# A hybrid encoder layer on one core: the small triangular inverse issued as 64x64 products on the diagonal quarters of TensorE

## The chip, the cores and the metric

The kernel runs on one core of one Trainium2 chip. The metric is the device time of one execution in microseconds (us), lower is better.

## The reference

One layer of an encoder on `x` of shape (1, 256, 2048), all in float32: a modulation of the stream from a vector `c`, one input projection, four groups of mixers side by side, an output projection with a layer norm, and a gated MLP with a second layer norm. The change touches one of the mixers, RWKV-7 time mixing, with 8 heads of 64 channels over 256 time steps:

```
def step(state, inp):
    r_t, w_t, k_t, v_t, a_t, b_t = inp
    sa = jnp.einsum('bhvk,bhk->bhv', state, a_t)
    state = (state * w_t[:, :, None, :] + sa[..., None] * b_t[:, :, None, :]
             + v_t[..., None] * k_t[:, :, None, :])
    return state, jnp.einsum('bhvk,bhk->bhv', state, r_t)
```

## The kernel before, in words

The kernel does not step through time. It cuts the 256 steps into two chunks of 128 and turns the recurrence inside a chunk into a 128x128 triangular system, of which it needs the inverse. With 8 heads and 2 chunks that makes 16 inverses. A unit `u` is a pair of heads; four inverses (2 heads x 2 chunks, index `p`) are worked on together, so there are `UNITS = 4` units, one after the other.

The inverse is built by doubling over `LEVELS = 6` levels. `DI` holds the inverse of the diagonal blocks found so far (`DT` is its transpose), `LT` the transposed triangular matrix, each as four 128x128 matrices side by side (512 columns). At level `l` the blocks grow from 2^l to 2^(l+1) rows, by two stages on TensorE and what follows each:

- stage `ld{l}` (PE, L1544 to L1554): four products of `LT` and `DI` into the PSUM bank `M[2]`; for l > 1 also four transposes of `DI` into `M[1]` (L1552). VectorE then masks `M[2]` with the pattern of the level into `XI` (L992), and ScalarE copies `M[1]` to `DT` (L616).
- stage `dx{l}` (PE, L1555 to L1564): four products of `DT` and `XI` into `M[0]`; VectorE adds them to `DI` (L1000). The last level multiplies the other way round into `M[1]` and adds to `DT` (L1003).

At levels 1 to 5 the blocks after the step have at most 64 rows, so `DI`, `DT` and `XI` are zero outside the two diagonal 64x64 quarters; level 6 joins the two quarters.

All matrix products go through the helper `mm` (L1390, the instruction has line L1391), so the trace shows them all under L1391, told apart by their tiles: `M<-DI,LT` is stage `ld`, `M<-XI,DT` stage `dx`, `M<-CFT,DI` on L1552 the transposes. One float32 product is two records in the trace, each a weight load (LDWEIGHTS, shown on the row PEld) and a MATMUL; a transpose is one record. Four products of a stage are therefore 8 records.

These stages are laid by hand between the products of the input projection. The projection streams the weight `w_in` in pieces `n`; each piece has two halves (`w_in_half`, L1441), in this stretch mostly 12 MATMULs of 256 columns each into the banks `G` (`G<-HHI,WHI` and its two companions, the splitting of float32 into high and low parts). The order on every engine is "one half of a piece, then one stage", through the table `RW` (L63) and `rw_stage` (L115):

```
RW = ["turn", "gram"] + [f"{s}{l}" for l in range(1, LEVELS + 1) for s in ("ld", "dx")] + \
     ["gram2", "rhs0", "sa0", "state", "rhs1", "sa1", "y1"]
```

VectorE does in a `dx` half one accumulation of the modulation (`ACC`, L829) ahead of the addition to `DI`, and in an `ld` half the splitting of the next weight piece (`WLO`, L809) behind the masking into `XI`. TensorE waits for VectorE by the semaphore `rw_dve` and VectorE for TensorE by `rw_pe`.

Some other stages use only 64 partitions of both operands (one head's rows): `gram`, `gram2` (`M<-AR,KH`), the indexer (`M<-BK,BQI`, L1615) and the attention scores (`M<-CK,CQ`). They are rows "64*128" in the trace: 64 rows and 128 columns of the array. `rows[0]` and `rows[1]` (L1488) are partitions 0 to 63 and 64 to 127.

Of the kernel before, what the change touches and what calls it, by code (L numbers as in the profile page):

```python
# [11 lines left out]
D, T, P = 2048, 256, 128  # L12
# [41 lines left out]
LEVELS = 6  # L54
# [108 lines left out]
def step(names, name, u):  # L163

    return u * len(names) + names.index(name) + 1


def encoder_layer(nc, x, c, w_mod, b_mod, w_in, rwkv_mu, rwkv_w0, rwkv_w2, rwkv_a0, rwkv_a2, rwkv_g2,
# [7 lines left out]
    def sb(name, shape, off_kb, dt=f32):  # L176
        return nc.alloc_sbuf_tensor_at(name, shape, dt, offset=base + int(off_kb * 1024))
# [29 lines left out]
    LT, DI, DT = sb("LT", [P, 4, P], 154.25), sb("DI", [P, 4, P], 156.25), sb("DT", [P, 4, P], 158.25)  # L207
    XI, ET = sb("XI", [P, 4, P], 160.25), sb("ET", [P, 4, P], 162.25)
# [56 lines left out]
    with ExitStack() as ctx:  # L265
# [4 lines left out]
        M = [ctx.enter_context(nc.psum_tensor(f"M{i}", [P, 512], f32)) for i in range(4)]  # L270
# [60 lines left out]
        def out_pair(b):  # L331
            return G[2 * (b % 2)], G[2 * (b % 2) + 1]
# [1056 lines left out]
        def _(pe):  # L1389
            def mm(out_, l, r, start=False, stop=False):  # L1390
                return pe.matmul(out_, l, r, start=start, stop=stop, skip_group_check=True)  # L1391
# [34 lines left out]
            for r in range(8):  # L1426
                if r >= 4:
                    pe.wait_ge(xt_act, r - 3)
                for q in range(4):
                    kt, t = 2 * r + q // 2, q % 2  # L1430
                    ins = pe.transpose(G[r % 4][:, q * P:(q + 1) * P], X0[:, t, kt * P:(kt + 1) * P], IDENT)
# [56 lines left out]
            rows = [slice(0, 64), slice(64, 128)]  # L1488
# [21 lines left out]
            def rwkv(u, stage):  # L1510
                def after_dve(name):
                    pe.wait_ge(rw_dve, step(RW_DVE, name, u))

                def after_act(name):
                    pe.wait_ge(rw_act, step(RW_ACT, name, u))

                def prob(h, i):
                    return 2 * h + i

                cu = slice(u * P, (u + 1) * P)  # L1520
                if stage == "turn":
                    pe.wait_ge(prep_dve, 2 * u + 2)
                    if u:
                        pe.wait_ge(rw_act, step(RW_ACT, "y1", u - 1))
                    else:
                        pe.wait_ge(gates, 2)
                    for q, src in enumerate((BH, KH)):
                        for i in range(2):
                            pe.transpose(M[2][:, (2 * q + i) * P:(2 * q + i + 1) * P], src[:, i * P:(i + 1) * P], IDENT)
                    for i in range(2):  # L1530
                        pe.transpose(M[3][:, i * P:(i + 1) * P], PA[:, 8 + u, i * P:(i + 1) * P], IDENT)
                    for i in range(2):

                        ins = mm(M[3][:, 256 + 2 * i:258 + 2 * i], RK[:, i * P:(i + 1) * P], HEADS2[:, 0:128:64],
                                 start=True, stop=True)
                elif stage == "gram":
                    after_act("turned")
                    after_dve("ar")
                    for h in range(2):
                        for i in range(2):  # L1540
                            bh = BH[rows[h], i * P:(i + 1) * P]
                            mm(M[h][:, i * T:(i + 1) * T], bh, AR[rows[h], i, :, :], start=i == 0, stop=True)
                            ins = mm(M[2 + h][:, i * P:(i + 1) * P], AR[rows[h], i, 0, :], bh, start=i == 0, stop=True)
                elif stage.startswith("ld"):  # L1544
                    l = int(stage[2:])
                    after_dve("inv0" if l == 1 else f"d{l - 1}")
                    for p in range(4):
                        ins = mm(M[2][:, p * P:(p + 1) * P], LT[:, p, :], DI[:, p, :], start=True, stop=True)
                    if l > 1:
                        ins.then_inc(rw_pe, 1)  # L1550
                        for p in range(4):
                            ins = pe.transpose(M[1][:, p * P:(p + 1) * P], DI[:, p, :], IDENT)  # L1552
                        ins.then_inc(rw_flip, 1)
                        return  # L1554
                elif stage.startswith("dx"):  # L1555
                    l = int(stage[2:])
                    after_dve(f"x{l}")
                    if l > 1:
                        after_act(f"dt{l}")
                    for p in range(4):  # L1560
                        if l < LEVELS:
                            ins = mm(M[0][:, p * P:(p + 1) * P], DT[:, p, :], XI[:, p, :], start=True, stop=True)
                        else:
                            ins = mm(M[1][:, p * P:(p + 1) * P], XI[:, p, :], DT[:, p, :], start=True, stop=True)  # L1564
                elif stage == "gram2":
                    after_dve(f"d{LEVELS}")
                    for h in range(2):
                        for i in range(2):
                            ins = mm(M[h][:, i * T:(i + 1) * T], KH[rows[h], i * P:(i + 1) * P], AR[rows[h], i, :, :],
                                     start=i == 0, stop=True)  # L1570
                elif stage == "rhs0":
                    after_dve("gf")
                    for h in range(2):
                        ins = mm(M[2][:, h * 64:h * 64 + 64], GTR[:, prob(h, 0), :],
                                 VTA[:, 0, u * P + h * 64:u * P + h * 64 + 64], start=True, stop=True)
                elif stage == "sa0":
                    after_act("rhs0")
                    for h in range(2):
                        ins = mm(M[3][:, h * 64:h * 64 + 64], DT[:, prob(h, 0), :], RH[:, h * 64:h * 64 + 64],
                                 start=True, stop=True)  # L1580
                elif stage == "state":
                    after_act("sa0")
                    for h in range(2):
                        hc = slice(h * 64, h * 64 + 64)
                        mm(M[0][:, hc], ET[:, prob(h, 0), :], SA[:, hc], start=True)
                        mm(M[0][:, hc], FTR[:, prob(h, 0), :], VTA[:, 0, u * P + h * 64:u * P + h * 64 + 64], stop=True)
                    mm(M[1][:, 0:P], TB[:, 0, 0, :], SA[:, :], start=True)
                    ins = mm(M[1][:, 0:P], TB[:, 1, 0, :], VTA[:, 0, cu], stop=True)
                elif stage == "rhs1":
                    after_dve("state")  # L1590
                    for h in range(2):
                        mm(M[2 + h][:, 0:64], AR[rows[h], 1, 0, :], MST[rows[h], :], start=True)
                        ins = mm(M[2 + h][:, 0:64], GTR[:, prob(h, 1), :],
                                 VTA[:, 1, u * P + h * 64:u * P + h * 64 + 64], stop=True)
                elif stage == "sa1":
                    after_act("rhs1")
                    for h in range(2):
                        ins = mm(M[0][:, h * 64:h * 64 + 64], DT[:, prob(h, 1), :], RH[:, h * 64:h * 64 + 64],
                                 start=True, stop=True)
                elif stage == "y1":  # L1600
                    after_act("sa1")
                    for h in range(2):
                        hc = slice(h * 64, h * 64 + 64)
                        mm(M[2 + h][:, 0:64], AR[rows[h], 1, 1, :], MST[rows[h], :], start=True)
                        mm(M[2 + h][:, 0:64], ET[:, prob(h, 1), :], SA[:, hc])
                        ins = mm(M[2 + h][:, 0:64], FTR[:, prob(h, 1), :],
                                 VTA[:, 1, u * P + h * 64:u * P + h * 64 + 64], stop=True)
                ins.then_inc(rw_pe, 1)
# [88 lines left out]
            for n in range(N0_OUT):  # L1697
                if n <= FIRST_CHUNKS and n % GROUP_CHUNKS == 0:
                    first_parts((n // GROUP_CHUNKS,))
                for half in range(2):  # L1700
                    w_in_half(n, half)
                    if (n, half) == (DONE_AT[5], 0):
                        pe.wait_ge(vw_act, 1)
                        for t in range(2):
                            ins = pe.transpose(G[3][:, 256 + t * P:256 + t * P + 68], VWT[0:68, t * P:(t + 1) * P],
                                               IDENT[0:68, 0:68])
# [71 lines left out]
            for r in range(8):  # L1778
# [3 lines left out]
                for q in range(4):  # L1782
                    kt, t = 2 * r + q // 2, q % 2
                    ins = pe.transpose(M[r % 4][:, q * P:(q + 1) * P], X1[:, t, kt * P:(kt + 1) * P], IDENT)
# [26 lines left out]
            with pe.Fori(0, N_DOWN_BLOCKS // 2) as i:  # L1811
                for bb in range(2):
                    pe.wait_ge(evac[bb], i * 2 + EV2[bb])
                    for j in range(CH_DOWN):
# [4 lines left out]
                        for kk in range(2):  # L1819
                            kt = 2 * j + kk  # L1820
                            ins = tm(n % RING, kk, kt, out_pair(bb), kt == 0, kt == FT - 1, FHI, FLO)
# [63 lines left out]
```

## Time and profile before

| | us |
|---|---|
| median of 3 runs | 1447.34 |
| lowest and highest run | 1444.68, 1455.34 |
| the profiled execution, whole | 1452.93 |
| its span, first to last instruction | 1450.9 |

The profile describes one execution, 5.6 us above the median. Busy times of engines add up instructions; for PE a MATMUL record lasts from its start until its result is out, and records overlap, so the pace of a stream is read from the starts of successive records and not from their durations. A row of the timeline with "x8" has merged eight records: its first number is the start of the first, its second the time from there to the end of the last.

### The profile page before, as it was taken

Reading aid. Unit: us, or ns where it says so; the run is one execution under the profiler, and the core shown is the slowest. Engines: PE = TensorE matmul, PEld = TensorE weight load, DVE = VectorE, ACT = ScalarE, POOL = GpSimd, SP = SyncE. Lnnn points to the kernel's source line nnn. Section 1 sums busy time; section 2 is a strip of 40 time slices with the busy share of each in tenths; the row PEclk is TensorE's granted clock in tenths of the full one; section 3 lists DMA queues with packets and bytes.
Section 4 is the critical chain, followed back from the end, with each engine's and each line's share of the span. In section 5 each row is a group of like instructions: output and inputs, shape, how many; then the busy total and the mean of one; then the engine's idle time right before and its main releaser. Section 6 shows DMA issues by size and latency. Waiting matters only on the chain.

```text
span 1450.9 us, 23180 instructions
## 1 busy us (share of the span) xinstructions
PE 1359.1 (94%) x8897; PEld 1234.7 (85%) x8897; DVE 977.9 (67%) x1275; ACT 538.0 (37%) x765; POOL 157.2 (11%) x221
## 2 busy tenths in 40 slices
PE   1989799999999999898999999999999999999994
PEld 1778789989787777788999999999999998888883
DVE  5776887787779866568877777555555555545545
ACT  1000433343333425434444344534443444343341
POOL 4332111100001101001710100000000000000001
PEclk9888989999999989999999999999999999999997
DMA  9999875655557644752577867544556546755551
GB/s 356 385 384 376 297 255 176 218 182 194 175 174 276 228 164 176 289 195 94 190 258 265 304 236 268 175 158 161 188 159 203 181 166 207 256 190 195 180 203 58
DMA packets 142818, 319.01 MB, mean 220 GB/s; under 512 B 12110, under 2 KB 19616, under 8 KB 141728
## 3 DMA queue, kind: packets, MB, share of 16 engines
q1 hardware_dynamic: 114528, 213.23, 43.8%
q0 software_dynamic: 28224, 104.87, 20.4%
q8 instruction: 45, 0.74, 0.2%
q14 instruction: 21, 0.17, 0.0%
HBM read 315.97 MB, written 2.10 MB: 219 GB/s over the span
## 4 chain that ended last, share of the span: by engine, by line
PE 74%; DVE 13%; DMA 8%; issue 2%; ACT 2%; POOL 0%; DVEq 0%; ACTq 0%; SPq 0%; POOLq 0%
PE G L1391 65%; PE M L1391 9%; DMA MODA<-in_w_mod_dram 5%; DVE ACC L829 4%; DMA RAW<-in_w_in_dram 2%; DVE WLO L809 2%; DMA RAW<-in_w_out_dram 1%; ACT WHI L514 1%; PE M L1552 0%; DVE X L1375 0%; DVE X L1384 0%; DVE SM L1118 0%; PE M L1654 0%; DVE SC L1106 0%; DVE X L1382 0%
## 5 line engine op out<-in xcount | busy, mean ns | idle before, releaser
L1391 PE MATMUL G<-HHI,WHI 128*128 128x256 f32 (+1 forms) x1744 | 504.4, 289 | 0.0
L1391 PE MATMUL G<-HLO,WHI 128*128 128x256 f32 (+1 forms) x1744 | 496.3, 285 | 0.0
L1391 PE MATMUL G<-HHI,WLO 128*128 128x256 f32 (+1 forms) x1744 | 496.2, 285 | 0.0
L1391 PEld LDWEIGHTS G<-HHI,WHI 128*128 128x128 f32 (+1 forms) x1744 | 336.7, 193 | 4.3 <-issue 3.7
L1391 PEld LDWEIGHTS G<-HLO,WHI 128*128 128x128 f32 (+1 forms) x1744 | 336.9, 193 | 0.5 <-issue 0.5
L809 DVE TENSOR_TENSOR WLO<-RAW,WHI 128x1024 fp32r<-128x1024 f32 x182 | 221.0, 1222 | 171.8 <-ACT WHI L514 168.8
L1391 PEld LDWEIGHTS G<-HHI,WLO 128*128 128x128 f32 (+1 forms) x1744 | 336.5, 193 | 0.0
L814 DVE TENSOR_TENSOR WLO<-RAW,WHI 128x1024 fp32r<-128x1024 f32 x174 | 217.6, 1270 | 143.9 <-ACT WHI L520 143.6
L514 ACT ACTIVATE WHI<-RAW 128x1024 fp32r<-128x1024 f32 x182 | 191.9, 1059 | 213.1 <-PE G L1391 171.4
L520 ACT ACTIVATE WHI<-RAW 128x1024 fp32r<-128x1024 f32 x174 | 179.9, 1054 | 191.8 <-PE G L1391 146.7
L829 DVE SCALAR_TENSOR_TENSOR ACC<-MODR,SM,ACC 128x1024 f32<-128x1024 f32 x118 | 150.7, 1277 | 17.9 <-DMA MODR<-in_w_mod_dram 15.5
L1391 PE MATMUL G<-WHI,FHI 128*128 128x512 f32 x352 | 136.9, 389 | 0.0
L1391 PE MATMUL G<-WLO,FHI 128*128 128x512 f32 x352 | 136.9, 389 | 0.0
L1391 PE MATMUL G<-WHI,FLO 128*128 128x512 f32 x352 | 136.9, 389 | 0.0
L1391 PE MATMUL G<-WHI,HHI 128*128 128x512 f32 x224 | 94.1, 420 | 4.1 <-DVE WLO L809 4.1
L1391 PE MATMUL G<-WHI,HLO 128*128 128x512 f32 x224 | 90.0, 402 | 0.0
L1391 PE MATMUL G<-WLO,HHI 128*128 128x512 f32 x224 | 89.6, 400 | 0.0
L454 POOL DMA_DIRECT2D MODR<-in_w_mod_dram x96 | 50.8, 529 | 357.9 <-DVE ACC L829 333.5
L1391 PEld LDWEIGHTS G<-WLO,FHI 128*128 128x128 f32 x352 | 66.1, 188 | 13.8
L1391 PEld LDWEIGHTS G<-WHI,FHI 128*128 128x128 f32 x352 | 66.1, 188 | 13.7
L1391 PEld LDWEIGHTS G<-WHI,FLO 128*128 128x128 f32 x352 | 66.1, 188 | 13.6
L1391 PE MATMUL G<-XT,RAW 128*128 128x256 f32 x256 | 66.2, 423 | 6.3 <-DVE XT L868 4.6
(275 smaller groups left out, 1430.9 us busy)
## 6 DMA issues: line engine op xcount, KB each, us to landing
RAW<-in_w_up_dram SPq DMA_DIRECT2D x176, 512.0 KB, 4.5
MODR<-in_w_mod_dram POOLq DMA_DIRECT2D x160, 512.0 KB, 5.6
RAW<-in_w_in_dram SPq DMA_DIRECT2D x88, 512.0 KB, 5.5
RAW<-in_w_down_dram SPq DMA_DIRECT2D x88, 512.0 KB, 4.3
MODA<-in_w_mod_dram POOLq DMA_DIRECT2D x32, 512.0 KB, 13.8
RAW<-in_w_out_dram SPq DMA_DIRECT2D x32, 512.0 KB, 4.5
X<-in_x_dram SPq DMA_DIRECT2D x2, 1024.0 KB, 9.3
XR<-in_x_dram POOLq DMA_DIRECT2D x2, 1024.0 KB, 6.6
```

Of the source, the lines that this page charges most:

```text
L454: pool.dma_start(MODR[:, t % RING, :], wm[:, t, ds(m * MOD_W, MOD_W)])\
L514: act.activation(WHI[:, s, :, :], RAW[:, s, :, :], ACT.Copy).then_inc(hi_done, 1)
L520: act.activation(WHI[:, s, :, :], RAW[:, s, :, :], ACT.Copy).then_inc(hi_done, 1)
L809: dve.tensor_tensor(WLO[:, s, :, :], RAW[:, s, :, :], WHI[:, s, :, :].bitcast(f32), ALU.subtract).then_inc(lo_done, 1)
L814: dve.tensor_tensor(WLO[:, s, :, :], RAW[:, s, :, :], WHI[:, s, :, :].bitcast(f32), ALU.subtract).then_inc(lo_done, 1)
L829: ins = dve.scalar_tensor_tensor(a, w, ck, a, ALU.mult, ALU.add)
L1391: return pe.matmul(out_, l, r, start=start, stop=stop, skip_group_check=True)
```

## The change

At levels 1 to 5 each 128x128 product becomes two products with weights of 64 rows and 64 columns: for k = 0 and 1, the quarter `w[r, p, r]` (r = the partitions of `rows[k]`) is multiplied with the 64 rows `x[r, p, :]`, all 128 columns of them, into the 64 partitions `r` of the same bank and columns as before. Level 6, the transposes, the waits, the banks and the semaphores' counts stay.

```diff
+                def product(bank, w, x, p, l):
+
+                    if l == LEVELS:
+                        return mm(bank[:, p * P:(p + 1) * P], w[:, p, :], x[:, p, :], start=True, stop=True)
+                    for k in range(2):
+                        r = rows[k]
+                        ins = mm(bank[r, p * P:(p + 1) * P], w[r, p, r], x[r, p, :], start=True, stop=True)
+                    return ins
...
                     for p in range(4):
-                        ins = mm(M[2][:, p * P:(p + 1) * P], LT[:, p, :], DI[:, p, :], start=True, stop=True)
+                        ins = product(M[2], LT, DI, p, l)
...
                         if l < LEVELS:
-                            ins = mm(M[0][:, p * P:(p + 1) * P], DT[:, p, :], XI[:, p, :], start=True, stop=True)
+                            ins = product(M[0], DT, XI, p, l)
```

The order of the instructions on PE around one `ld` stage, before (`M<-DI,LT` is the stage's products, the size is partitions x columns of the moving operand, "x4" are four in a row):

```order
L1391 MATMUL G<-HLO,WHI 128x256
L1391 MATMUL G<-HHI,WLO 128x256
L1391 MATMUL M<-DI,LT 128x128 x4
L1552 MATMUL M<-CFT,DI 128x128 x4
L1391 MATMUL G<-HHI,WHI 128x256
```

and of the changed kernel at the same place:

```order
L1391 MATMUL G<-HLO,WHI 128x256
L1391 MATMUL G<-HHI,WLO 128x256
L1391 MATMUL M<-DI,LT 64x128 x8
L1561 MATMUL M<-CFT,DI 128x128 x4
L1391 MATMUL G<-HHI,WHI 128x256
```

Nothing has moved; four products on 128 partitions have become eight on 64, between neighbours that use all 128 rows. The same at a `dx` stage of PE, before:

```order
L1391 MATMUL G<-HLO,WHI 128x256
L1391 MATMUL G<-HHI,WLO 128x256
L1391 MATMUL M<-XI,DT 128x128 x4
L1391 MATMUL G<-HHI,WHI 128x256
L1391 MATMUL G<-HLO,WHI 128x256
```

and changed:

```order
L1391 MATMUL G<-HLO,WHI 128x256
L1391 MATMUL G<-HHI,WLO 128x256
L1391 MATMUL M<-XI,DT 64x128 x8
L1391 MATMUL G<-HHI,WHI 128x256
L1391 MATMUL G<-HLO,WHI 128x256
```

Here too the projection's MATMULs stand directly on both sides. No other engine's order changes.

## Rows read from the trace of the kernel before

**Rows 1.** The page: busy time by engine, and the chain that ended last

```profile
PE 1359.1 (94%) x8897; PEld 1234.7 (85%) x8897; DVE 977.9 (67%) x1275; ACT 538.0 (37%) x765; POOL 157.2 (11%) x221
...
PE 74%; DVE 13%; DMA 8%; issue 2%; ACT 2%; POOL 0%; DVEq 0%; ACTq 0%; SPq 0%; POOLq 0%
```

**Rows 2.** Windows: two levels, then all four units; busy, granted clock, DMA

```profile
210.50:215.59 5.09, 5.09 (x47) 5.09 (x46) 3.20 (x5) 1.54 (x2) 0.05 (x1) 1.00 0.46 146
215.59:220.68 5.09, 5.09 (x47) 5.09 (x46) 3.71 (x5) 1.55 (x2) 0.52 (x2) 1.00 0.47 142
205.00:412.00 207.00, 198.60 (x1522) 184.90 (x1521) 162.25 (x266) 70.11 (x148) 21.67 (x41) 0.99 0.59 189
```

**Rows 3.** Waits of PE for others, 205 to 412 us: total, times, longest

```profile
PE M L1391 <- DVE DI L982: 2.9, 4, 1.0
...
PE M L1391 <- DVE DI L1000: 1.2, 4, 0.4
```

**Rows 4.** Groups of PE by form: count, busy, mean ns, idle before

```profile
L1391 PE MATMUL M<-DI,LT 128*128 128x128 f32 x192 | 26.3, 280 | 4.1 <-DVE DI L982 2.9 <-DVE DI L1000 1.2
L1391 PE MATMUL M<-XI,DT 128*128 128x128 f32 x160 | 21.5, 277 | 0.0
```

**Rows 5.** Timeline of PE: a dx and an ld stage among the projection

```profile
214.57 0.28 PE L1391 MATMUL G<-HHI,WLO 128*128 128x256 f32 x1
214.69 1.06 PE L1391 MATMUL M<-XI,DT 128*128 128x128 f32 x8
215.50 0.36 PE L1391 MATMUL G<-HHI,WHI 128*128 128x256 f32 x1
215.71 0.28 PE L1391 MATMUL G<-HLO,WHI 128*128 128x256 f32 x1
...
217.91 0.60 PE L1552 MATMUL M<-CFT,DI 128*128 128x128 f32 x4
```

**Rows 6.** Timeline: what VectorE does in one level

```profile
216.18 0.68 DVE L1000 TENSOR_TENSOR DI<-M,DI 128x512 f32<-128x512 f32 x1
...
218.11 0.69 DVE L992 TENSOR_TENSOR XI<-M,CBT 128x512 f32<-128x512 f32 x1 [1.25 <-PE M L1391]
218.72 1.28 DVE L829 SCALAR_TENSOR_TENSOR ACC<-MODR,SM,ACC 128x1024 f32<-128x1024 f32 x1
220.13 1.23 DVE L809 TENSOR_TENSOR WLO<-RAW,WHI 128x1024 fp32r<-128x1024 f32 x1
```

**Rows 7.** Timeline: stage gram2, 64 rows of the array, full ones around it

```profile
236.55 0.28 PE L1391 MATMUL G<-HHI,WLO 128*128 128x256 f32 x1
236.55 0.14 PEld L1391 LDWEIGHTS G<-HHI,WHI 128*68 128x68 f32 x1
...
236.91 0.28 PE L1391 MATMUL G<-HHI,WLO 128*68 128x256 f32 x1
237.12 1.14 PE L1391 MATMUL M<-AR,KH 64*128 64x256 f32 x8
238.19 0.39 PE L1391 MATMUL G<-HHI,WHI 128*128 128x256 f32 x1
238.41 0.28 PE L1391 MATMUL G<-HLO,WHI 128*128 128x256 f32 x1
```

**Rows 8.** Timeline: two heads of the indexer, one product on each row half

```profile
437.18 0.28 PE L1391 MATMUL G<-HHI,WLO 128*128 128x256 f32 x1
437.39 0.49 PE L1391 MATMUL M<-BK,BQI 64*128 64x128 f32 x4
437.81 0.39 PE L1391 MATMUL G<-HHI,WHI 128*128 128x256 f32 x1
437.92 0.19 PEld L1391 LDWEIGHTS G<-HLO,WHI 128*128 128x128 f32 x1
438.03 0.28 PE L1391 MATMUL G<-HLO,WHI 128*128 128x256 f32 x1
```

**Rows 9.** Timeline: from 64-row products into transposes, in the attention

```profile
462.01 0.38 PE L1391 MATMUL M<-CK,CQ 64*128 64x256 f32 x1
462.32 0.55 PE L1654 MATMUL M<-CFT,PB 128*128 128x128 f32 x3
462.70 0.22 PE L1391 MATMUL M<-CV,PTB 128*128 128x64 f32 x1
```

## The prediction

> **What bounds the kernel now.** I read the page first. TensorE is busy 94% of the span and holds 74% of the chain that ended last [rows 1], so time added to PE is time added to the kernel, unless PE happens to wait where it is added. So the second view is the stretch in which the changed stages lie, 205 to 412 us: PE is busy 198.6 of 207 us at a granted clock of 0.99 [rows 2]. The third is who makes PE wait there: for the changed stages it waited only 2.9 us for `DI` of L982 (4 times, once per unit, ahead of `ld1`) and 1.2 us for `DI` of L1000 [rows 3]. A level (one `dx` and one `ld` stage with two halves of the projection) takes 5.09 us, and PE is busy in all of it, twice in a row [rows 2].
>
> VectorE is not far behind. Per level it has 0.69 (`XI`), 1.28 (`ACC`), 1.23 (`WLO`) and 0.68 us (`DI`), together 3.9 us [rows 6], and the masking into `XI` had 1.25 us of idle time ahead of it, waiting for PE. A faster PE would soon be held by this chain (0.9 us of PE's own stage + the way to VectorE + 3.9 us make up the 5.1); a slower one is not, so what the change adds isn't swallowed there.
>
> **What is changed, in numbers.** 4 units x 5 levels x 2 stages = 40 stages, of which 20 are `dx`, 4 are `ld1` and 16 are `ld2` to `ld5` with transposes behind the products. In the trace they are the 160 records of `M<-XI,DT` and 160 of the 192 of `M<-DI,LT` [rows 4]; the other 32 belong to level 6. After the change each stage has 16 records in place of 8, half of them on the upper left quarter and half on the lower right one.
>
> *The products themselves.* Now the eight records of a stage start at 214.69, and the next stream at about 215.58 (its second MATMUL, 215.71, less one pace of 0.12; the recorded first start, 215.50, overlaps the stage's last record) [rows 5]: 0.89 us, 0.111 us a record. The moving operand keeps its 128 columns, so one record on a quarter takes no less. If the two quarters ran one behind the other, a stage would need 16 x 0.11 = 1.77 us. The rows speak against that: in `gram2`, four records of 256 columns on partitions 0 to 63 and four on 64 to 127 take 1.14 us from the first start to the last end [rows 7]. Of that 0.17 us are the way out of the array (a 128-column record lasts 0.28 us [rows 4] at a pace of 0.11). At a pace of 0.216 us (twice the 0.108 of the 128-column records) eight in a row would be 1.73 us, and four are 0.86; 0.86 + 0.17 leave 0.11 us for the load of the first weights. So the two halves run beside each other, although in program order the four of one half stand ahead of the four of the other. In the changed stage the halves alternate every two records, which asks for less looking ahead. I take 8 x 0.108 = 0.86 us: 0.03 us less per stage than now.
>
> *Going into the smaller shape and out again.* This is the cost that the diff does not show. In `gram2` the last full record starts at 236.91 and the second full one behind the stage at 238.41, 1.50 us later [rows 7]. The work in between is 0.12 + 4 x 0.216 + 0.12 = 1.10 us. So 0.40 us are lost at the two borders. The indexer gives the same by itself: 437.18 to 438.03 are 0.85 us, of which 0.12 + 2 x 0.108 + 0.12 = 0.46 are work, and 0.39 are lost [rows 8]. It splits as follows. In: the first small record starts 0.21 us behind the last full one instead of 0.12, and its weights are loaded only then instead of ahead (the 0.11 us above), together 0.20. Out: the first full MATMUL starts late and the second 0.22 us behind it instead of 0.12, again 0.20. Between full stages of different kinds there is no such loss: from 214.57 to 215.71 are 1.14 us, which is 0.12 + 0.89 + 0.12 [rows 5].
>
> The Trainium skill has a rule for this, TensorEngine Tiling (Array Packing), Tiling Modes (Key Properties): going over to another tiling mode, not merely to another tile, drains the engine. The 0.40 us in two stages of this trace agree; the page gives no price.
>
> Two corrections. The weights of a quarter have 64 columns, and a load of 68 columns took 0.14 us where one of 128 took 0.19 [rows 7, 8]; so the load laid bare on the way in should be 0.05 us shorter: 0.15 in place of 0.20. Whether a quarter's load behaves so isn't in the trace; without it the way in stays at 0.20. And behind `ld` stages come transposes: in the attention, transposes follow a 64-row record of 256 columns by 0.31 us instead of 0.216, and three of them take 0.38 instead of 0.33 us [rows 9]: 0.15 us for the way out.
>
> *The sum.*
> - 20 `dx`: 0.15 in + 0.20 out - 0.03 = 0.32, together 6.4 us.
> - 16 `ld2` to `ld5`: 0.15 + 0.15 - 0.03 = 0.27, together 4.3 us.
> - 4 `ld1`: PE waits there for VectorE anyway [rows 3], long enough to hide the way in: 0.20 - 0.03 = 0.17, together 0.7 us.
>
> That is 11.4 us; 13.2 us if the load on the way in isn't shorter (36 x 0.05 more). Nothing hides it, since PE's waits for `DI` of L1000 are 1.2 us in all. VectorE, ScalarE, the queues and the transfers keep their work, and get some more room. I take +12 us: 1452.9 to 1464.9 us for an execution such as the profiled one. That one lies 5.6 us above the median of the three runs; moved to the median, 1447.3 + 12 = 1459.3, which I round to 1459 us, 0.8% slower. A measurement of this kernel can tell about 1% (14.5 us) from no change, so the forecast sits just inside that line.
>
> **What isn't in the trace, bounded from both sides.** No record before uses a part of the array's columns, and none has two row halves writing into one PSUM bank. Borders: from 0 (then the sum is 40 x -0.03 = -1.2 us) to the 0.40 us of the 64-row stages in full and twice that if narrowing the columns drains again (+13 to +29 us). I take the value of the nearest rows. The granted clock: the stretch has 0.99 [rows 2]; the half-empty array could make it fall more often, at 0.95 some 0.04 x 207 = 8 us. I take 0.
>
> **The rivals.**
>
> *The two quarters run one behind the other* (slower beyond doubt). The place is every product of the 40 stages, the price 0.86 us a stage: 34 us on top of 11.4, together +46 us, 1493 us. It decides as soon as the hardware keeps the halves apart because they write the same bank; in all rows with overlapping halves each half has a bank of its own (`M[h]`). Against it: the halves write different partitions, and nothing in the rows shows a record held back by a bank. The Trainium skill speaks for it on one page and against it on another: TensorEngine Tiling (Array Packing), Restrictions and Gotchas (Gotcha 1: PSUM Pressure) says that different row tiles can't use one PSUM bank at a time and that software has to see to it; PSUM — Partial Sum Buffer, PSUM bank collisions raise a hardware error, says that different column tiles may, on disjoint partitions, and that the hardware doesn't stall. No run here shows either yet. 10%.
>
> *PE is not fed fast enough.* Per level PE now takes 24 + 16 + 4 = 44 pairs of load and MATMUL in 5.09 us, 58 ns an instruction; after the change 60 pairs in about 5.7 us, 47 ns. If the supply can't do better than 58 ns, a level takes 120 x 58 = 6.94 us, 1.85 more, over 20 levels +37 us; half-way +18 us, which with the borders partly hidden gives 1465 to 1484 us. For it: nothing in the rows sustains 47 ns for long. Against: the pace of 0.12 us of the projection's pairs is explained by its 256 columns, and 16 instructions of `gram2` are through in less than 0.9 us [rows 7]. 8%.
>
> *The borders cost nothing here* (not slower). All rows with a border have 64 rows and 128 columns; the loss might belong to something that these stages have beside, such as the semaphore wait at their start. Then only the 0.03 us a stage remain: -1.2 us, 1446 us. Against it: the way out has no wait and costs 0.20 us all the same. 12%.
>
> *Faster by more than 1%* would need 0.36 us out of each stage of 0.89, with the same number of columns streamed and VectorE's chain of 3.9 us right behind; I see no mechanism, 2%.
>
> **How the numbers follow.** The forecast, two quarters beside each other with a paid border of 0.2 to 0.45 us in each stage, gets 68%: its own range is +7 to +19 us, 1454 to 1466 us. Of it about a third lies above the 1% line (1461.8 us), since the unshortened load, a somewhat dearer border or the clock are enough for that, and since the runs of one kernel differ by several us (1444.7 to 1455.3). So slower by over 1%: 0.68 x 0.37 = 0.25, + 0.10 + 0.08 = 0.43. Within 1%: 0.68 x 0.63 = 0.43 + 0.12 = 0.55. Faster: 0.02. The range 1446 to 1477 us holds the case of free borders at its low end and half of the case of slow supply at its high end; what is left out is the serial case and the tails.
>
> **What would show it.** Right: in the changed timeline a stage `dx` between two runs of projection MATMULs shows 16 records, the two quarters' first starts only some ns apart, and from the last full MATMUL ahead to the second one behind about 1.45 us instead of 1.14; a level of 5.6 to 5.7 us instead of 5.09; loads of `M<-DI,LT` shorter than 0.19 us; PE's total wait for `DI` of L982 smaller. Wrong: a level of 7 us or more with starts 0.11 us apart (serial quarters) or unevenly spaced with idle "issue" time ahead (supply); a level of 5.1 us (free borders); a granted clock in 205 to 425 us clearly below 0.99. If the level is as forecast and the end isn't, the difference has been taken up by a later wait.

## The result and the profile after

The changed kernel takes 1458.3 us (median of 18 runs, 1453.6 to 1464.6), the kernel before in the same sessions 1453.4 us (18 runs, 1441.8 to 1459.9). The ratio is 1.005 with a 95% interval of 1.0032 to 1.0067: 7 us slower, between 4.7 and 9.7 (the medians alone lie 5 us apart, the means 7.3). Measurably slower, and less than 1%. The forecast was +12 us.

The page and the windows of the changed kernel, one level and all four units (columns as in [rows 1, 2]):

```profile
PE 1362.7 (94%) x9217; PEld 1225.9 (84%) x9217; DVE 978.5 (67%) x1275; ACT 538.3 (37%) x765; POOL 157.7 (11%) x221
```

```profile
210.70:216.38 5.68, 5.68 (x64) 5.07 (x62) 3.71 (x4) 1.55 (x2) 0.53 (x1) 1.00 0.32 89
203.50:419.00 215.50, 207.74 (x1840) 182.57 (x1837) 162.01 (x265) 70.14 (x148) 21.77 (x41) 0.99 0.58 180
```

There are 320 more records of MATMUL. A level in which PE sets the pace takes 5.68 us instead of 5.09 [rows 2]; the granted clock is 0.99 as before. The groups of PE and of its weight loads show the new shape:

```profile
L1391 PE MATMUL M<-DI,LT 64*64 64x128 f32 x320 | 21.8, 275 | 3.3 <-DVE DI L982 2.9 <-DVE DI L1000 0.4
L1391 PE MATMUL M<-XI,DT 64*64 64x128 f32 x320 | 21.8, 275 | 0.0
...
L1391 PE MATMUL M<-DI,LT 128*128 128x128 f32 x32 | 4.2, 275 | 0.0
```

```profile
L1391 PEld LDWEIGHTS M<-DI,LT 64*64 64x64 f32 x320 | 17.0, 132 | 7.6 <-DVE DI L982 4.0 <-DVE DI L1000 1.4 <-issue 1.3
```

Twice as many records as [rows 4] have a busy time no larger (21.8 us against 26.3, of which 4.2 for level 6 now stand apart), because busy time counts overlapping records once: the two quarters run side by side. A load of 64 columns takes 0.13 us. The timeline of PE at a `dx` and an `ld` stage, to be laid beside [rows 5]:

```profile
213.05 0.28 PE L1391 MATMUL G<-HHI,WLO 128*128 128x256 f32 x1
213.26 1.09 PE L1391 MATMUL M<-XI,DT 64*64 64x128 f32 x16
214.28 0.39 PE L1391 MATMUL G<-HHI,WHI 128*128 128x256 f32 x1
214.50 0.28 PE L1391 MATMUL G<-HLO,WHI 128*128 128x256 f32 x1
...
215.69 0.28 PE L1391 MATMUL G<-HHI,WLO 128*128 128x256 f32 x1
215.90 1.09 PE L1391 MATMUL M<-DI,LT 64*64 64x128 f32 x16
216.92 0.66 PE L1561 MATMUL M<-CFT,DI 128*128 128x128 f32 x4
```

Sixteen records are through in 1.09 us, their last 0.17 us on the way out included; one behind the other their starts alone would span 16 x 0.11 = 1.8. The first records of the two quarters start 6 ns apart. From the last full MATMUL ahead (213.05) to the second one behind (214.50) are 1.45 us, where before it was 1.14 [rows 5]: 0.31 more, all of it at the borders. Going in costs 0.21 us from start to start instead of 0.12 and a load laid bare; coming out, the second MATMUL follows the first by 0.22 us instead of 0.12.

So the local picture is the forecast one. Yet 20 levels x 0.59 us would be 11.8 us, and the measured 7 us (at most 9.7) are less. The length of a level, read from one masking into `XI` (VectorE, L992) to the next, shows where it went. Two levels of unit 1, before and after (timeline of VectorE; in brackets its idle time ahead and who ended it):

```profile
269.45 0.69 DVE L992 TENSOR_TENSOR XI<-M,CBT 128x512 f32<-128x512 f32 x1 [1.20 <-PE M L1391]
274.32 0.69 DVE L992 TENSOR_TENSOR XI<-M,CBT 128x512 f32<-128x512 f32 x1 [1.25 <-PE M L1391]
279.18 0.69 DVE L992 TENSOR_TENSOR XI<-M,CBT 128x512 f32<-128x512 f32 x1 [1.25 <-PE M L1391]
```

```profile
269.75 0.69 DVE L992 TENSOR_TENSOR XI<-M,CBT 128x512 f32<-128x512 f32 x1 [1.52 <-PE M L1391]
274.71 0.69 DVE L992 TENSOR_TENSOR XI<-M,CBT 128x512 f32<-128x512 f32 x1 [1.34 <-PE M L1391]
279.66 0.69 DVE L992 TENSOR_TENSOR XI<-M,CBT 128x512 f32<-128x512 f32 x1 [1.33 <-PE M L1391]
```

4.87 and 4.86 us before, 4.96 and 4.95 after: 0.09 more, not 0.59. These two levels have 18 of the projection's MATMULs in them and not 24, so PE has less to do there. The first level of units 2 and 3, with 16 and 8 of them, even gets shorter (4.86 before, 4.81 after). PE's waits for `DI` of L1000, which [rows 3] had at 1.2 us in 4 times, are

```profile
PE M L1391 <- DVE DI L1000: 0.4, 2, 0.2
```

in the changed kernel. Summed from the first to the sixth `XI` of each unit, the four units take 103.4 us before and 112.0 after, +8.6 us. The levels add up to that: the four just named give 0.1, the fifth of each unit 0.44 to 0.47 (it ends in `ld6`, which stays full), the other twelve 0.48 to 0.62. The experiments ask two things: is the cost really the border and not the products, and what swallowed it in those four levels?

### The profile page after: what moved, and what is told of

It reads as the page before. It is cut to its first block, busy times and chain, and to the rows that moved or that the text cites. A ratio compares the mean times of both kernels' runs of the same rounds, so it can differ in the third digit from the quotient of the medians.

```text
span 1455.4 us, 23820 instructions
## 1 busy us (share of the span) xinstructions
PE 1362.7 (94%) x9217; PEld 1225.9 (84%) x9217; DVE 978.5 (67%) x1275; ACT 538.3 (37%) x765; POOL 157.7 (11%) x221
## 4 chain that ended last, share of the span: by engine, by line
PE 73%; DVE 14%; DMA 8%; issue 2%; ACT 2%; POOL 0%; DVEq 0%; ACTq 0%; SPq 0%; POOLq 0%
PE G L1391 64%; PE M L1391 8%; DMA MODA<-in_w_mod_dram 5%; DVE ACC L829 5%; DVE WLO L809 2%; DMA RAW<-in_w_in_dram 2%; DMA RAW<-in_w_out_dram 1%; PE M L1561 1%; ACT WHI L514 0%; DVE SC L1106 0%; DVE SM L1118 0%; DVE X L1375 0%; DVE X L1384 0%; DVE SM L1104 0%; DVE RN L917 0%
## 5 line engine op out<-in xcount | busy, mean ns | idle before, releaser
L1391 PE MATMUL G<-XT,RAW 128*128 128x256 f32 x256 | 63.2, 408 | 8.3 <-DVE XT L868 4.5
```

## The experiments

The theory under test (A): each stage on quarters pays for going into the small shape and out again, 0.3 us, whatever number of products stands in between; the quarters overlap; and in four levels VectorE's chain sets the pace and takes the cost up. "Levels" below are the lengths between successive `XI` in the profiled execution, of which each kernel has one; "paced by PE" are those of 5.09 us before that end in a changed stage. They repeat to 0.01 us. The first level of unit 0 doesn't: it took 5.78 us before and 6.44 in a kernel that has less work there, so a sum over all units is good to about 1 us, and a single level says more.

**One border with a single product in it.**

```diff
-                    if l == LEVELS:
+                    if l == LEVELS or not (p == 0):
```

> At levels 1 to 5 only the product of p = 0 goes to the quarters, the other three stay full. Theory A (the cost is the passage from the full array to the small shape and back, once per stage): a stage costs 0.15 to 0.20 in + 0.20 out + nothing for the products, so the time is that of the changed kernel or up to 1 us more, +7 to +9 us on before, ratio 1.005 to 1.006; from the last full MATMUL ahead of a dx stage to the second one behind it about 1.48 us counting the three full products. Rival B (each product on quarters is dearer than a full one): a quarter of the changed kernel's +7 us, about +2 us.

Measured: ratio 1.0075 (1.0046 to 1.0104), 6.7 to 15.1 us; first to sixth `XI` +10.4 us. Levels paced by PE take 5.76 us, the four with slack 5.01 to 5.02. A `dx` stage:

```profile
216.52 0.28 PE L1391 MATMUL G<-HHI,WLO 128*128 128x256 f32 x1
216.73 1.30 PE L1391 MATMUL M<-XI,DT 64*64 64x128 f32 x10
217.79 0.36 PE L1391 MATMUL G<-HHI,WHI 128*128 128x256 f32 x1
217.99 0.28 PE L1391 MATMUL G<-HLO,WHI 128*128 128x256 f32 x1
```

1.47 us from 216.52 to 217.99 (the merged row holds the four records of the quartered product and the six full ones). A full stage has 1.14 [rows 5], so with a quarter of the small products the cost is not a quarter but the whole, 0.33 us. Rival B (+2 us) is out.

**Two borders a stage.**

```diff
-                    if l == LEVELS:
+                    if l == LEVELS or not (p in (0, 2)):
```

> Products p = 0 and 2 on quarters, 1 and 3 full, so each of the 40 stages goes into the small shape twice. Theory A: 0.35 to 0.40 us more per stage than with one border, all of it on PE: 14 to 16 us more than the changed kernel, +21 to +25 us on before, ratio about 1.016. Rival B: half of the changed kernel's excess, +3 to +4 us.

Measured: ratio 1.0165 (1.0124 to 1.0207; 5 runs), +24 us. Levels paced by PE take 6.43 us, 0.67 more than with one border, and a `dx` stage 1.81 instead of 1.47:

```profile
224.54 0.28 PE L1391 MATMUL G<-HHI,WLO 128*128 128x256 f32 x1
224.75 1.64 PE L1391 MATMUL M<-XI,DT 64*64 64x128 f32 x12
226.15 0.36 PE L1391 MATMUL G<-HHI,WHI 128*128 128x256 f32 x1
226.35 0.28 PE L1391 MATMUL G<-HLO,WHI 128*128 128x256 f32 x1
```

Each further round trip costs another 0.34 us: twice the passages, twice the cost.

**The quarters in another order.** All four products of the upper left quarter, then the four of the lower right:

```diff
-                    for p in range(4):
-                        ins = product(M[2], LT, DI, p, l)
+                    for k, p in [(k, p) for k in range(2) for p in range(4)] if l < LEVELS else [(0, p) for p in range(4)]:
+                        ins = quarters(M[2], LT, DI, p, (k,)) if l < LEVELS else product(M[2], LT, DI, p, l)
```

and the same for `M[0]`; `quarters` is the loop over `k` of the change as a function.

> The same 16 records a stage, but all four products of the upper left quarter first, then the four of the lower right. Theory A (the engine looks only some 7 instructions ahead of the oldest one that waits, as stage gram of before showed, where the second row half began with the fifth record of the first): the second quarter starts 4 records late, 0.43 us more per stage, 40 stages, 17 us more than the changed kernel, +24 us on before, ratio 1.017. Rival B (it sees the whole stage): as the changed kernel, +7 us. Rival C (no overlap at all in this order): 0.86 us more per stage, +41 us.

Measured: ratio 1.0219 (1.0177 to 1.0261; 6 runs), +32 us on before, between 26 and 38. Levels paced by PE take 6.65 us, 0.97 more than the changed kernel's, 0.49 a stage:

```profile
218.11 0.28 PE L1391 MATMUL G<-HHI,WLO 128*128 128x256 f32 x1
218.32 1.58 PE L1391 MATMUL M<-XI,DT 64*64 64x128 f32 x16
219.83 0.39 PE L1391 MATMUL G<-HHI,WHI 128*128 128x256 f32 x1
220.05 0.28 PE L1391 MATMUL G<-HLO,WHI 128*128 128x256 f32 x1
```

The same stage in a timeline that begins at 219.0 us, so that the merged row starts with the first record still running then:

```profile
218.81 1.09 PE L1391 MATMUL M<-XI,DT 64*64 64x128 f32 x12
```

Its row holds the last twelve of the sixteen records, the first of which starts at 218.81. Up to there four records went one at a time in 0.49 us (218.32 to 218.81); behind it twelve take 1.09 us, which is what eight pairs side by side took in the changed kernel: the eight of the second quarter set the time, and the last four of the first run beside them. So the second quarter starts at 218.81, with the fifth record of the first. The stage takes 12.5 paces where the alternating order takes 8. Rival B and rival C are out; the mechanism is the one expected for A, 0.06 us a stage dearer, which makes 2.4 us. First to sixth `XI` of all units is 135.5 us, 32.1 more than before, against the 24 expected for the whole; of the gap some 5 us are a lower granted clock (last section), so that 27 are left, and the dearer stages account for those.

**More PE time without a border.** The kernel before, with product 3 of each stage issued twice:

```diff
-                    for p in range(4):
+                    for p in (0, 1, 2, 3, 3) if l < LEVELS else range(4):
```

> The kernel before, with the full product p = 3 of each of the 40 stages issued twice (same values): 2 records, 0.22 us of pure PE time a stage and no border. Theory A (in 4 of the 20 levels PE has slack because VectorE's chain sets the pace: two levels of unit 1 whose halves have 9 projection MATMULs, and the first level of units 2 and 3; there only the addition in the ld stage counts): 8.9 - 4 x 0.22 = 8.0 us, these levels 4.86 to 5.08 us and the others 5.09 to 5.53. Rival B (PE bound everywhere): all levels 0.44 us longer, +8.9 us. The levels in the trace decide, the total can't.

Measured: ratio 1.003 (1.0006 to 1.0054), so 0.9 to 7.8 us. The levels: 5.54 us where it was 5.09, and 5.09 or 5.10 in the four where it was 4.86 or 4.87, within 0.02 us of what A said (5.53 and 5.08). PE has slack in just those levels. First to sixth `XI`, all units: 111.4 us, +8.0, which looks like the 8.0 expected and is so by chance: 1.1 of it is the first level of unit 0, where 0.44 was due. The interval of the total lies just below 8.0.

**VectorE out of the way, without and with the change.** The same edit in both kernels:

```diff
-                        mod_add(*divmod(q, KT))
+                        mod_add(*divmod(q, KT), 512 if rw_stage(n, half)[1].startswith("dx") else MOD_W)
```

with `mod_add` working on that many columns. These two kernels leave out half of the columns in the modulation's additions that lie in `dx` stages, so they don't compute the layer; they only take 0.53 us a level from VectorE.

> The kernel before, with VectorE's modulation accumulation in the dx stages cut from 1024 to 512 columns (the other half of these rows' contribution is left out of the modulation), 0.53 us less for VectorE per level. Theory A (VectorE's chain sets the pace of 4 of the 20 levels): these levels fall from 4.86 to what PE needs, 4.4 us (levels 2 and 3 of unit 1) and 4.65 us (first level of units 2 and 3), the others stay at 5.09; in all 1.5 to 2 us faster than before. Rival B (PE sets the pace everywhere): no level changes.

> The same cut in the changed kernel. Theory A: with VectorE out of the way every one of the 20 levels pays the full 0.59 us against the light kernel before it: 4.96 us in levels 2 and 3 of unit 1, 5.2 us in the first level of units 2 and 3, 5.68 in the others; first to sixth XI of all units together +10.5 to +11.5 us on the light kernel before, where the unlightened pair had +8.6. Rival B (something else than VectorE's chain shortens these levels): they stay at 4.81 to 4.96 and the difference stays at 8.6 us.

Measured against before: 0.9989 (0.9959 to 1.0019) and 1.0029 (1.0004 to 1.0053); the second median lies 8.5 us above the first. The two levels of unit 1 took 4.36 and 4.36 us without the change,

```profile
277.35 0.69 DVE L992 TENSOR_TENSOR XI<-M,CBT 128x512 f32<-128x512 f32 x1 [1.27 <-PE M L1391]
281.71 0.69 DVE L992 TENSOR_TENSOR XI<-M,CBT 128x512 f32<-128x512 f32 x1 [1.27 <-PE M L1391]
```

and 4.96 and 4.96 us with it:

```profile
277.76 0.69 DVE L992 TENSOR_TENSOR XI<-M,CBT 128x512 f32<-128x512 f32 x1 [1.52 <-PE M L1391]
282.72 0.69 DVE L992 TENSOR_TENSOR XI<-M,CBT 128x512 f32<-128x512 f32 x1 [1.59 <-PE M L1391]
287.68 0.69 DVE L992 TENSOR_TENSOR XI<-M,CBT 128x512 f32<-128x512 f32 x1 [1.59 <-PE M L1391]
```

Here the change costs 0.60 us a level, where with VectorE's full work it cost 0.09. That settles these two levels: PE alone needs 4.36 us for them, so in the kernel before it had 0.50 us of slack in each, and 4.36 + 0.60 is the 4.96 of the changed kernel. The levels paced by PE kept 5.09 and 5.68. In the first level of units 2 and 3 the cut took 0.53 us off, to 4.33 us (4.65 was expected), so VectorE did set their length; but with the change they rose only to 4.57 and 4.51, not to 5.2. The sum over all units went up by 10.2 us (102.0 to 112.2), a little under the 10.5 expected. Ahead of these levels VectorE works through the set-up of the inverse up to the first `XI` without a pause; in the kernel before:

```profile
320.66 0.69 DVE L989 TENSOR_TENSOR DT<-DT,CFT 128x512 f32<-128x512 f32 x1
321.27 0.68 DVE L992 TENSOR_TENSOR XI<-M,CBT 128x512 f32<-128x512 f32 x1
```

That `XI` has no wait for PE ahead of it, so what PE loses in `ld1` is still in slack there. The same rows of the two light kernels have no wait there either. It fits the smaller rise; no run isolates it.

**One stage kind at a time.** `product` on quarters only where `bank is M[0]` (`dx`), then only where it is `M[2]` (`ld`):

> Only the dx stages on quarters. Theory A: 0.31 us a level where PE sets the pace (5.40 us), nothing in the four levels where VectorE does (4.86, because its chain runs from one ld stage to the next and the dx stage lies beside it); first to sixth XI of all units together about +5 us. Rival B: 0.31 us in all 20 levels, +6.2 us.

> Only the ld stages on quarters. Theory A: 5.09 + 0.28 = 5.37 us in the levels that PE paces; in the four that VectorE paces the passage into the small shape lies in PE's wait for VectorE and the products are 0.03 to 0.05 us shorter, so 4.81 to 4.84 us there. With the dx-only kernel (5.41 and 4.86) the two parts add up to the changed kernel's 5.68 and 4.81. Rival B: all levels 0.28 us longer, 5.14 us in the short ones.

One execution each, with a profile: levels paced by PE 5.41 and 5.37 us, the slack ones of unit 1 4.87 and 4.81, first to sixth `XI` +5.5 and +4.2 us on before (0.9 and 1.0 of them in the first level of unit 0, where the changed kernel has 0.5). The borders cost 0.32 us a `dx` stage and 0.28 an `ld` stage where PE sets the pace, add up to the 0.59 of both, and disappear in the slack levels, in `ld` even with 0.05 us gained.

**Half the columns.** Since the border can't be saved, the question is whether the quarters can earn it. The moving operand of a diagonal quarter is zero outside 64 of its 128 columns. Level 1 stays full, which leaves zeros in the other quarters of `M[0]`; levels 2 to 5 become

```diff
-                    if l == LEVELS:
+                    if l in (1, LEVELS):
...
-                        ins = mm(bank[r, p * P:(p + 1) * P], w[r, p, r], x[r, p, :], start=True, stop=True)
+                        o = slice(p * P + 64 * k, p * P + 64 * k + 64)
+                        ins = mm(bank[r, o], w[r, p, r], x[r, p, r], start=True, stop=True)
```

> Level 1 as full products (so that the off-diagonal quarters of M[0] and M[2] hold zeros and masked values), levels 2 to 5 on quarters with only the 64 columns of the moving operand that aren't zero. Theory A (a record's pace on a quarter is set by the columns streamed and the columns loaded, both halved, 0.055 to 0.06 us): a stage's products take 0.45 us, the borders stay at 0.31 per dx and 0.28 + 0.03 per ld stage, so a level takes 4.83 us against 5.09 before and 5.68 after; 32 stages, 3 to 5 us faster than before, ratio 0.997. Rival B (the pace of 0.109 us is a floor of the record or of its load): as the changed kernel at these levels, 5.6 us, and +5 us on before.

Measured: 1448.4 us (median of 12 runs), ratio to before 0.9968 (0.9947 to 0.9989), 1.6 to 7.7 us faster than before, and 10 us (medians) to 12 us (ratios) faster than the changed kernel. Levels paced by PE take 4.87 us (expected 4.83), and a `dx` stage 1.04 us where before it was 1.14:

```profile
221.04 0.28 PE L1391 MATMUL G<-HHI,WLO 128*128 128x256 f32 x1
221.25 0.68 PE L1391 MATMUL M<-XI,DT 64*64 64x64 f32 x16
221.86 0.39 PE L1391 MATMUL G<-HHI,WHI 128*128 128x256 f32 x1
222.08 0.28 PE L1391 MATMUL G<-HLO,WHI 128*128 128x256 f32 x1
```

The stage is 0.41 us shorter than the changed kernel's 1.45 with the same eight pairs in it, so a record's pace is 0.05 less than 0.109, about 0.058 us. The gain is largest where VectorE sets the pace: those four levels fall from 4.86 to between 4.39 and 4.41 us, 0.46 each against 0.22 elsewhere, because VectorE's chain waits in each level for the products of `ld`, and these are now shorter: its idle time ahead of `XI` falls from 1.25 to 0.78 us. It is the fastest here of the kernels that do the whole work.

## Why the prediction was right, and where it wasn't

*What bounds it*: right. PE's stage time went straight into the level wherever PE set the pace.

*The products on quarters*: right. The quarters overlap, 0.87 us instead of 0.89 for a stage, although both write one PSUM bank. The serial rival (+46 us) is out. The Trainium skill, PSUM — Partial Sum Buffer, PSUM bank collisions raise a hardware error, says that different column tiles may use one bank at the same time on disjoint partitions. This trace agrees: the records of the two quarters start 6 ns apart in one bank. They are different row tiles as well, so the other statement weighed in the prediction doesn't hold for every pair of row tiles.

*The borders*: right in kind and in size. (The prediction's "No record before uses a part of the array's columns" is a slip: the MATMULs of 128 rows and 68 columns in its own [rows 7] do, and PE goes from 128 columns to 68 without any loss.) Forecast 0.32 for `dx` and 0.27 for `ld`; measured 0.31 to 0.32 and 0.28. The load laid bare on the way in is shorter for 64 columns, as taken from the 68-column row. The one-border and two-border kernels show that the passage is what costs. The rival of free borders is out by the same rows.

*The supply of instructions*: the rival is out. The changed level has 60 pairs in 5.68 us, and the records of a stage follow each other at an even 0.109 us.

*The sum*: this step failed. It said "Nothing hides it, since PE's waits for `DI` of L1000 are 1.2 us in all" and charged all 20 levels alike. Behind that stands the sentence on VectorE, "a slower one is not, so what the change adds isn't swallowed there", which was read from levels of unit 0 only. The 1.2 us were four waits, one in each of four levels that VectorE paces [rows 3]. In those four levels the forecast charges 4 x 0.59 = 2.4 us and the trace shows 0.1. The wait doesn't say how much more would fit: it was 0.3 us, and the slack was 0.50 (4.86 less the 4.36 us that PE needs). Over the stretch 11.4 us were forecast and 8.6 came, 2.3 of the gap in these four levels; the rest, about 0.5, is spread over five levels that grew by 0.48 to 0.54 us instead of 0.59, and wasn't taken apart further. The sign that PE's wait for `DI` of L982 would get smaller didn't come: it stayed at 2.9 us.

*The total*: the measured 4.7 to 9.7 us hold 8.6 but not 12. The time lay inside the stated range, and slower by less than 1% was the likelier of the cases forecast, but the size was too large by a half and more. That 1459 us were forecast and 1458.3 measured is luck: the median before was 1447.3 in 3 runs and 1453.4 in 18, and those 6 us made up for what the forecast had too much.

*The mean granted clock* of an execution goes some way to explain why totals scatter more than levels. It is on record for 52 executions of the kernel before, all beside the experiments, and for 18 of the changed one, and a mean lower by 0.001 goes with about 1 us more (1.1 and 0.9). Brought to 0.967, the two take 1452.1 and 1460.0 us: 8 us, near the 8.6 of the levels. The same for the two light kernels gives 10, as their levels do. These are estimates from a line through the runs of each kernel.

## What to carry to other kernels

Going from full-array matmuls to a tile of the array and back costs some 0.3 to 0.4 us here, however much or little stands in between; so put as much work as possible between two passages, and count passages before counting products. Splitting a block-diagonal product over diagonal quarters wins nothing by itself: the quarters overlap, but each still streams all columns. It paid here only when the columns that are zero were dropped as well, with the quarters alternating in the program; with all columns, one quarter behind the other cost 0.49 us a stage more. And when a cost repeats over levels, read the length of every level, not of one: a small wait marks a level in which part or all of the next cost is free, and the wait doesn't measure how much.

## What the runs showed of the hardware that was not expected

How near the work of another tile must stand. In the order with one quarter first, the second quarter's first record started 0.49 us late, together with the fifth record of the first quarter, so with four records (eight instructions) of it ahead. With two records in between it starts 6 ns behind. It looks as if TensorE sees only a short way ahead; these two distances are all that was tried on quarters. Stage `gram` of the kernel before, on row halves, shows the same: the second half begins at 200.44 us, with the fifth record of the first (200.43).

The granted clock. The kernels with two borders and with the other order show stretches at half the clock in the middle of the changed stages that neither kernel of the pair has there. The window of 276 to 284 us with two borders, and of the kernel changed as given:

```profile
276.00:284.00 8.00, 8.00 (x44) 6.26 (x44) 3.72 (x5) 1.55 (x2) 0.53 (x1) 0.57 0.39 124
```

```profile
276.00:284.00 8.00, 7.99 (x87) 6.83 (x86) 6.04 (x7) 3.12 (x5) 1.06 (x2) 1.00 0.66 199
```

A mean granted clock of 0.57 is 1.2 GHz for nearly all of the window, against 2.4 GHz, and PE got through 44 records instead of 87. The kernel with the other order has the same 0.57 in the same window. PE was busy without a pause from 272 us on, part of it in records on quarters. Both kernels have a second such stretch in unit 0: from 211 to 216 us their clock is 0.66, where the pair has 1.00. Together that is some 10 us at half the clock in each, worth about 5 us (an estimate: half of it), and with it their first levels take 8.99 and 9.22 us in unit 0, and 8.39 and 9.34 in unit 1. But these are single executions; such stretches lie in other places in every profile, and over the whole execution the clock of the two (0.968 and 0.966) is no lower than in the kernel before (0.965). That the small shape brings them on is not shown.
